# Modulation chunks ahead of all S5 groups in the front stage, S5 groups one block later

### What is the reference?

```python
def decoder_layer(x, c, h0_re, h0_im, conv_past, p):
    mod = silu(c) @ p['w_ada'] + p['b_ada']
    shift_m, scale_m, gate_m, shift_f, scale_f, gate_f = split(mod, 6)
    h = rms_norm(x, p['norm1_g']) * (1 + scale_m) + shift_m
    z = h @ p['w_in']                       # [S5 u | gMLP u | gMLP v | gate_a | gate_b]
    y5, h_re, h_im = s5_scan(s5_u, h0_re, h0_im, ...)   # 32 groups, 64 complex states each
    ...
    x = x + gate_m * (merged @ p['w_out'])
    h2 = rms_norm(x, p['norm2_g']) * (1 + scale_f) + shift_f
    f, conv_new = conv_ffn(h2, ...)
    return x + gate_f * f, ...
```

### What was edited?

TensorE turns B ahead of modulation chunks 0 and 1, and does chunks 2 and 3 before any la_kc; each pair of la_kc then stands one block later. ScalarE does the statistics of eight row tiles in one run, and la one block later. VectorE does modulation and the first diagonals right after two WP groups; kc, LC quarters and WP quarters move one block later, table angle 0 behind kc(7). GpSimd waits for four diagonals before its LC group.

```diff
--- before.py
+++ after.py
@@ -222,6 +222,7 @@
                     if j:
                         e.wait_ge(s_rrow, j)
                     if j == 0:
+                        e.wait_ge(s_dg, 4)
                         lc_last()
                     e.dma_start(out=rbad[:], in_=K.bada.rearrange("(o n) -> o n", o=1)[:, cs].to_broadcast([17, 512])).then_inc(s_rb, 16)
                     e.wait_ge(s_lcd, 4)
@@ -270,14 +271,14 @@
                             ins = e.matmul(pb[3][:, q * 128:(q + 1) * 128], WP[sg % 2][:, jj, ri, 4 * q:4 * q + 4, :, :].rearrange("p a b c -> p (a b c)"),
                                            CP[:, ri, 4 * q:4 * q + 4, :, :].rearrange("p a b c -> p (a b c)"), start=(ri == 0), stop=(ri == 1))
                     ins.then_inc(s_kps, 1)
-                e.wait_ge(s_cT, 1)
-                mod(0)
-                mod(1)
                 e.wait_ge(s_B, 32)
                 for ri in range(2):
                     for h in range(16):
                         ins = e.transpose(pb[1 + ri][:, h * 16:(h + 1) * 16], Bn[ri].rearrange("p (c h) -> p h c", h=16)[:, h, :], ident[0:16, 0:16])
                 ins.then_inc(s_Bps, 1)
+                e.wait_ge(s_cT, 1)
+                mod(0)
+                mod(1)
                 e.wait_ge(s_C, 64)
                 for ri in range(2):
                     for b in range(4):
@@ -288,10 +289,7 @@
                 for k in range(4):
                     e.transpose(pb[0][:, 296 + k * 44:296 + (k + 1) * 44], wcn[:, k, :], ident[0:44, 0:44])
                 e.transpose(pb[0][:, 472:488], bgn, ident[0:16, 0:16]).then_inc(s_tps, 1)
-                e.wait_ge(s_acol, 2)
-                e.wait_ge(s_CT, 10)
-                la_kc(0)
-                la_kc(1)
+                e.wait_ge(s_wc, 4)
                 mod(2)
                 mod(3)
 
@@ -354,23 +352,27 @@
                     ins.then_inc(s_rps, 1)
                 turn(0)
                 states_turn()
-                la_kc(2)
-                la_kc(3)
+                e.wait_ge(s_acol, 2)
+                e.wait_ge(s_CT, 10)
+                la_kc(0)
+                la_kc(1)
                 row(0)
                 turn(1)
                 proj(0)
                 row(1)
-                la_kc(4)
-                la_kc(5)
+                la_kc(2)
+                la_kc(3)
                 turn(2)
                 proj(1)
                 row(2)
-                la_kc(6)
-                la_kc(7)
+                la_kc(4)
+                la_kc(5)
                 turn(3)
                 proj(2)
                 row(3)
                 turn_sample()
+                la_kc(6)
+                la_kc(7)
                 proj(3)
                 proj(4)
                 e.wait_ge(s_ua, 17)
@@ -462,29 +464,28 @@
                     if j:
                         e.wait_ge(s_rout, 16 * j)
                     e.copy(rrow, pb[6][0:17, :]).then_inc(s_rev, 1)
-                stats(range(4))
-                la(0)
-                la(1)
-                stats(range(4, 8))
+                stats(range(8))
                 evict(0)
                 e.wait_ge(s_tst, 1)
                 e.copy(K.sT[:].rearrange("p a r n -> p (a r n)"), pb[7]).then_inc(s_sT, 1)
-                la(2)
-                la(3)
+                la(0)
+                la(1)
                 row(0)
                 evict(1)
                 u_evict(0, range(8, 12))
                 row(1)
-                la(4)
-                la(5)
+                la(2)
+                la(3)
                 evict(2)
                 u_evict(1, range(12, 16))
                 row(2)
-                la(6)
-                la(7)
+                la(4)
+                la(5)
                 evict(3)
                 u_evict(2, range(16, 17))
                 row(3)
+                la(6)
+                la(7)
                 table(0)
                 u_evict(3)
                 table(1)
@@ -741,13 +742,9 @@
                 e.wait_ge(s_zero, 3)
                 wp_group(0)
                 wp_group(1)
-                e.wait_ge(s_wp, 2)
-                kc(0)
                 ts(ph2[:, 0, :], th[:], 8.0 / TWO_PI, None, ALU.mult)
                 frac(ph2[:, 0, :], phB[:], phI[:])
                 ts(ph2[:, 1, :], ph2[:, 0, :], 16.0, None, ALU.mult)
-                lc_group(0)
-                kc(1)
                 modulation()
 
                 def factors():
@@ -772,27 +769,30 @@
                         e.tensor_tensor(hT[:, 4 * h:4 * h + 4, 2048:T].rearrange("p k (n j) -> p k n j", j=8), smt[h], sh_, ALU.add).then_inc(s_smp, 1)
                 for t in range(4):
                     diag(t)
-                evict(0, wp_quarter, 2)
+                evict(0, lc_quarter, 0)
+                for t in range(4, 8):
+                    diag(t)
+                kc(0)
+                kc(1)
+                evict(1, wp_quarter, 2)
+                for t in range(8, 12):
+                    diag(t)
                 kc(2)
                 kc(3)
-                for t in range(4, 8):
-                    diag(t)
-                evict(1, lc_quarter, 1)
                 wp_group(3)
                 states()
-                for t in range(8, 12):
+                evict(2, lc_quarter, 1)
+                for t in range(12, 16):
                     diag(t)
+                factors()
                 kc(4)
                 kc(5)
-                evict(2, lc_quarter, 2)
-                factors()
-                for t in range(12, 16):
-                    diag(t)
+                evict(3, lc_quarter, 2)
+                diag(16)
                 kc(6)
                 kc(7)
                 e.wait_ge(s_kc, 12)
-                evict(3, table_quarter, 0)
-                diag(16)
+                table_angle(0)
                 table_angle(1)
                 sample()
                 table_angle(2)
```

### What does the profiler show before the change?

The page is one execution under the profiler, slowest core; times in us unless marked ns, Lnnn a source line. Parts: engine busy times, 40 slices in busy tenths (PEclk is TensorE's granted clock), DMA queues, the critical chain, the costliest instruction groups (busy, mean ns, idle before and its releaser), DMA issues. The chain is left out here.

```text
span 1148.8 us, 18974 instructions; the slowest of 8 cores (1134.4 to 1148.8 us)
## 1 busy us (share of the span) xinstructions
PE 1038.7 (90%) x6544; PEld 552.0 (48%) x6544; DVE 764.1 (67%) x1220; ACT 495.9 (43%) x729; POOL 311.2 (27%) x279
## 2 busy tenths in 40 slices
PE   1588966897999899999999889999999999998997
PEld 1576633445655444444444434444444555554443
DVE  5867859993666545555599767777225999996222
ACT  2624552554344444544455535444113555553111
POOL 4131102214100202210200255544224444442222
PEclk9879985778999999999999999999999999998999
DMA  9777327937300344674499699995233455530222
GB/s 140 200 146 149 62 112 154 195 71 84 63 1 1 42 51 52 79 128 74 117 263 262 135 123 129 132 124 74 74 110 121 64 74 79 75 47 13 92 110 92
DMA packets 132971, 118.13 MB, mean 103 GB/s; under 512 B 35556, under 2 KB 117252, under 8 KB 132844
## 3 DMA queue, kind: packets, MB, share of 16 engines
q0 software_dynamic: 102576, 52.47, 37.0%
q1 hardware_dynamic: 30300, 64.44, 18.0%
HBM read 146.24 MB, written 22.56 MB: 147 GB/s over the span
## 5 line engine op out<-in xcount | busy, mean ns | idle before, releaser
L1948 PE MATMUL pp<-hT,gy_region 128*128 128x512 bf16 (+1 forms) x1376 | 302.5, 380 | 5.4 <-DMA gy_region<-w_up 2.9
L1948 PEld LDWEIGHTS pp<-hT,gy_region 128*128 128x128 bf16 x1376 | 132.9, 97 | 166.4 <-issue 8.9
L1960 PE MATMUL pp<-wdn,aT 128*128 128x512 bf16 x748 | 163.1, 381 | 0.0
L1859 POOL TENSOR_TENSOR aT<-Cg,Cv 128x1024 bf16<-128x1024 f32 (+1 forms) x44 | 103.3, 2348 | 162.7 <-DVE Cv L2057 100.3
L1960 PEld LDWEIGHTS pp<-wdn,aT 128*128 128x128 bf16 x748 | 73.6, 98 | 88.9 <-issue 1.7
L1984 ACT ACTIVATE Cv<-pp,bcv,wc 128x1024 f32<-128x1024 f32 (+1 forms) x44 | 52.9, 1201 | 62.9 <-PE pp L1948 62.9
L2011 ACT ACTIVATE junk<-x1t 128x1024 bf16<-128x1024 f32 x17 | 18.0, 1057 | 141.0 <-POOL x1t L1871 141.0
L1984 ACT ACTIVATE Cg<-pp,bcv,wc 128x1024 f32<-128x1024 f32 (+1 forms) x44 | 52.9, 1201 | 57.6 <-PE pp L1948 57.6
L1871 POOL TENSOR_TENSOR x1t<-x1t,yt 128x512 f32<-128x512 f32 x34 | 43.0, 1265 | 126.0 <-DVE yt L2100 126.0
L1588 DVE SCALAR_TENSOR_TENSOR tB<-tB,tZ 128x512 f32<-128x512 f32 (+1 forms) x40 | 24.4, 611 | 78.6 <-ACT tZ L1474 78.6
L1406 PE MATMUL pp<-hT,wga 128*128 128x512 bf16 (+1 forms) x320 | 67.0, 353 | 5.3 <-DMA wyb<-w_gm_out 5.3
(11 more groups left out here) (344 smaller groups left out, 1898.0 us busy)
## 6 DMA issues: line engine op xcount, KB each, us to landing
gy_region<-w_up POOLq DMA_DIRECT2D x44, 512.0 KB, 9.1
xt<-x SPq DMA_DIRECT2D x17, 512.0 KB, 11.7
x1t<-x_scratch SPq DMA_DIRECT2D x17, 512.0 KB, 3.3
y<-x1t SPq DMA_DIRECT2D x17, 512.0 KB, 2.6
wad<-w_ada POOLq DMA_DIRECT2D x8, 1024.0 KB, 15.3
wdn<-w_down POOLq DMA_DIRECT2D x8, 704.0 KB, 9.4
xtB<-x SPq DMA_DIRECT2D x9, 512.0 KB, 9.5
x_scratch<-xtB SPq DMA_DIRECT2D x9, 512.0 KB, 13.8
```

The costliest lines, as they stand in the source:

```text
L1859: e.tensor_tensor(aT[:, i, 0:m], Cg[n % 2][:, 0:m], Cv[n % 2][:, 0:m], ALU.mult).then_inc(s_at, 1)
L1948: ins = e.matmul(ps[:, c0:c0 + n_], W[:, k, half, :], h2T[:, k, t0 + c0:t0 + c0 + n_], start=(k == 0), stop=(k == 7))
L1960: ins = e.matmul(ps[:, h * 512:(h + 1) * 512], aT[:, kc, loc:loc + 128], wdn[:, kc, h * 512:(h + 1) * 512], start=(kc == 0), stop=(kc == 21))
```

### What were the times without the change?

| | before |
|---|---|
| time, median of 3 runs | 1157.89 us (1154.4 to 1211.29) |
| span of the profiled execution, slowest core | 1148.8 us |
| spans of the eight cores | 1134.4 to 1148.8 us |
| granted TensorE clock, die 0 and die 1 | 0.952, 0.957 |
| PE, DVE, ACT, POOL busy | 90%, 67%, 43%, 27% |

### What happened to the run time?

Change in run time: +2.3%.

The changed kernel takes 1180.07 us (median of 6 runs, 1178.32 to 1181.55), against 1154.68 us for the kernel before in the same comparison: a ratio of 1.0232, with a 95% interval of 1.0213 to 1.0251. It is slower by 25.4 us. In some executions of any of these kernels one die runs at a lower clock and the time is some per cent longer; the ratios leave these out, the medians do not, which is why the ratio stands for 26.8 us and the medians lie 25.4 apart.

A forecast was written before the change was run, and what follows sets the result against it. Only the front stage changes, paced by TensorE's order, then by table angles, sines and table stores. Terms -12.5 - 2 + 5.8 + 5.5 + 7.5 = +4.3 us on 1157.9 gave 1162 us, range 1151 to 1169.

The forecast's parts named there:

- two of the three places: VectorE's last WP group and states ahead of block 2's evictions, 5.5 us; four table angles in one row, 7.5 us.
- start of turning block 0: Front stage: VectorE reaches modulation at 47 us, TensorE the first turn at 48.6 us, 12.5 us earlier.
- the turn itself: Turn of block 0 on TensorE: no longer paced by slow diagonals, it may save 2 us more.
- block 2's turn to row 2: Turn 2 stalls about 5.5 us, as VectorE's last WP group and states stand ahead of block 2's evictions.
- one S5 pair more: TensorE, front stage: the first S5 pair now follows the first turn, and a pair costs 5.8 us.
- projection 3 to the next stage: End of front stage: four angle groups in one row after kc(7) add 7.5 us before the table stores.
- The stall of turn 2: VectorE's last WP group and states, behind kc(3), delay block 2's evictions; TensorE stalls about 5.5 us.
- The tail: Front stage's end: last S5 or turning work to last sine grows from 15.7 to about 23 us, 7.5 more.

### Why was the prediction wrong?

The forecast was 1162 us, slower by 4 us, in a range of 1151 to 1169. Measured were 1180.07 us, slower by 25.4 (ratio 1.0232). The side was right, the size was not.

The main cause of the loss is VectorE's order. Behind the change VectorE does work late in its single queue at three places that TensorE or the end of the stage waits for: block 2's evictions, behind a WP group and the states (TensorE waits 5.8 us); the KC eviction kc(4), behind the table factors (4.9 us); and four table angles with the sample in one row behind the last KC eviction, which put the last sine 23.7 us behind the last S5 product and leave a hole of 5.4 us in projection 3. With just these three places mended, and ScalarE's sines put in the matching order, the kernel took 1155.86 us, a ratio of 1.006: 19.9 of the 26.8 us that the ratio of 1.0232 stands for on 1154.7 us. Mended one at a time the places gave back 7.7, 5.5 and 6.9 us, each to within about 5 us.

The forecast had seen two of the three places and priced them nearly right. Its sum, +4.3 us, missed the measured shift of 27.0 by 22.7, and most of that lies in three of its steps: the start of the first turn came 4.6 us earlier and not 12.5 (7.9 us), and two waits of TensorE for KC evictions, with the slow products behind them, had been put at nothing and cost 5.5 and 5.4 us.

Step by step, by the shift of TensorE's timeline on the profiled cores (core 2 before, core 1 after):

| term | forecast, us | measured, us |
|---|---|---|
| start of turning block 0 | -12.5 | -4.6 |
| the turn itself | -2 | -3.1 |
| the S5 pair behind it, as before but with a wait for kc(0) | 0 | +5.5 |
| row weights, up to block 2 | 0 | +1.6 |
| block 2's turn to row 2 | +5.5 | +7.4 |
| S5 pair behind row 2, with a wait for kc(4) | 0 | +5.4 |
| block 3, up to the sample's turn | 0 | +0.3 |
| one S5 pair more, which stands ahead of projection 3 | +5.8 | +5.7 |
| projection 3 to the next stage | +7.5 | +8.8 |
| sum | +4.3 | +27.0 |

- "TensorE the first turn at 48.6 us: 12.5 us earlier" failed, by 7.9 us. VectorE was ready at 43.5 us, even ahead of the 47 foreseen, and then idled 11.6 us. TensorE waited 15.5 us for the weights of modulation chunk 3, which landed 26.8 us after their issue at 26.9 us. Chunk 3 began at 52.6 us on average in the kernel before, and over all cores of the eight kernels profiled here between 49.9 and 54.4. Over the eight cores the start of the turn moved by only 3.6 us on average. The forecast counted the S5 work and the GpSimd group ahead of the modulation, and had no term for when the last load lands. On the profiled core of the kernel before the wait did not show, because an S5 pair ran in just that time; on four of its eight cores it does, 1.8 to 4.7 us long. Sending the projection weights later, to take them out of chunk 3's way, left chunk 3 at 51.8 us, where kernels with the early load had it at 51.8 to 53.3. So its own load sets that time; it goes out when chunk 1 has freed the buffer, and is on the way together with 4 MB of row tiles (that these slow it is argued, and was not tried).
- With that the exchange turns over. The first S5 pair (la_kc 0 and 1) had been free, since it filled the wait for chunk 3. Now one pair more, of 5.7 us, stands between the first turn and projection 3, on a path that gained only 4.6 us at its start. The forecast had the size of that pair right (5.8 us); it placed it behind the first turn, where a pair stood before as well, and the extra one shows ahead of projection 3.
- That taking GpSimd's group away from beside the modulation would help is borne out by the traces (no run moved that group alone). The modulation's second step fell from 4.74 to 0.30 us, the diagonals from 1.2 to 0.29, and the turn was 3.1 us shorter where 2 were forecast. But the contention moved rather than went away: GpSimd's group now runs beside block 0's evictions, where VectorE's LC steps take up to 1.75 us instead of 0.68 and its diagonals for block 1 and kc(0) come late. The six slowed steps took 3.7 us longer in all, and four diagonals (1.9 us) now stand ahead of kc(0); how much of the wait each made, no run took apart. TensorE waits 3.9 us for kc(0) there, and its next sixteen products run slowly. The forecast had no term for that. By the Trainium skill, "SBUF — State Buffer", section "SBUF: two separate sides", VectorE and GpSimd share one pair of ports as an exclusive lock, held for a whole instruction; a VectorE operation with two inputs in SBUF contends with a GpSimd one that reads SBUF. The traces agree: the operations with both inputs in SBUF are those that grew (0.68 to 1.75 us), and the evictions from PSUM in between stayed at 0.81. The same section of the Trainium skill names operations in a two-port mode as well; the diagonals of the kernel before, 1.2 us long beside GpSimd, may be such, but no run shows their mode.
- The stall of turn 2 was named, with its cause, and given as 5.5 us; the wait itself was 5.8, and 7.4 us with what follows it. With an LC group and the states moved into VectorE's idle time ahead of kc(2), and the last WP group spread between the evictions, that place alone gave back 7.7 us of the time.
- The table factors were overlooked. They took 7.2 us before too (8.3 after), but ahead of block 3's diagonals, beside ScalarE's row roots. Now they stand behind the diagonals, after 3.5 us of waiting for those roots, and TensorE waits 4.9 us for kc(4). With only the factors put back ahead of the diagonals that wait fell to 0.92 us, the products behind it took 2.02 us, and 5.5 us came back.
- The tail was right in mechanism: four table angles in one row behind the last KC eviction were forecast to put the last sine about 23 us behind the last S5 product, and it came 23.7 us behind it, where the kernel before has 15.5 behind its last turning work. In all 7.5 us were forecast and 8.8 measured. Putting one table angle and the sample ahead of the last two KC evictions, with the sines in that order, gave back 6.9.
- Each of the two KC waits, for kc(0) and kc(4), cost more than its length: the sixteen products behind it ran at a granted clock of 0.50 (1.2 GHz) and took 3.75 us instead of 2.02.

Some 6 to 7 us of the loss stay when these three places are mended. Averaged over the cores, that kernel leads the kernel before by 7.1 us when the states are turned, is level with it at the sample's turn (0.3 us later), and begins the next stage 6.1 us later. The last step is the S5 pair that now stands ahead of projection 3. The lead that would have paid for it goes in waits before: 2.9 us for kc(0) on every core, and 3.8 to 5.5 us for kc(2) or the row weights, where the kernel before waits 2.5 to 3.6. So the rest is in part TensorE's order and in part work of VectorE that still comes late; no run took these apart.

### What carries over to other kernels?

Work that stands ahead of a wait on a transfer is free as long as it fits into that wait; before moving it, find when the last of those loads lands, on all cores, and not only how long the engine was busy before. When one engine's order is shifted by a block, lay the other engines' queues beside it again: work that lay in their waits, like the factors, the last WP group and the table angles here, lands in front of what the first engine needs next. One such place cost some 5 to 8 us, and three of them together made 19.9 of the 26.8 us.

### What did the runs show of the hardware?

A wait of 4 to 5 us on TensorE was followed by 3.6 us at a granted clock of 0.50, in the changed kernel behind both KC waits; that added 1.7 us to each. In the kernel with VectorE's order mended a KC wait of 5.48 us was again followed by sixteen products in 3.75 us, while one of 1.32 us was followed by 2.02 us. A wait of 2.9 us, for kc(0) in that kernel, went either way: on core 0 the clock stayed at 1.00 from 73.35 to 75.20 us and the products took 2.02 us, on core 4 it was 0.50 in the same stretch and they took 3.76.
